# VectorE's chain for dt moved into the first group of the convolution's projection, and its PSUM bank read ahead of the parameters' wait

**Trace summary.** One profiled execution on the slowest core, in us unless ns is written; L12 is line 12 of the kernel. 1 busy time (PEld: TensorE's weight loads), 2 busy tenths in 40 slices (PEclk: granted clock), 3 DMA queues, 4 the chain that ended last, 5 costly groups with the idle time before them and its releaser, 6 DMA issues.

```text
span 2544.4 us, 34125 instructions
## 1 busy us (share of the span) xinstructions
PE 2524.6 (99%) x12345; PEld 2062.7 (81%) x12345; DVE 1587.9 (62%) x2458; ACT 1174.7 (46%) x2120; POOL 325.4 (13%) x256
## 2 busy tenths in 40 slices
PE   8999999999999999999999999999999999999999
PEld 6887887788888888887877888888888777887777
DVE  5745767567777336737676467775345677647765
ACT  6533545434333225336354444333246555565563
POOL 1023302020111001215020101110010001210010
PEclk9999999999999999999999999999999999999999
DMA  5433342333333453452444333333334322332322
GB/s 132 97 80 67 83 91 75 67 99 93 97 99 92 101 111 86 87 82 70 91 84 69 81 95 95 99 98 95 96 84 108 83 60 63 90 96 75 83 59 75
DMA packets 399488, 221.96 MB, mean 87 GB/s; under 512 B 52704, under 2 KB 376320, under 8 KB 399104
## 3 DMA queue, kind: packets, MB, share of 16 engines
q1 hardware_dynamic: 399360, 220.26, 35.6%
HBM read 218.12 MB, written 2.10 MB: 87 GB/s over the span
## 4 chain that ended last, share of the span: by engine, by line
PE 95%; DVE 3%; issue 1%; DMA 1%; ACT 0%; SPq 0%; DVEq 0%; ACTq 0%
PE pg L579 28%; PE pg L581 28%; PE pg L580 28%; PE pm L679 3%; PE pm L2442 1%; DVE w_lo L574 1%; PE pm L2324 1%; PE pm L2416 1%; PE pm L2274 1%; PE pm L2222 1%; PE pm L2456 1%; PE pm L2483 1%; PE pm L2225 0%; PE pm L2205 0%; PE pm L2197 0%
## 5 line engine op out<-in xcount | busy, mean ns | idle before, releaser
L574 DVE TENSOR_TENSOR w_lo<-w_raw,w_hi 128x1024 fp32r<-128x1024 f32 (+3 forms) x440 | 541.5, 1232 | 537.6 <-ACT w_hi L569 536.0
L579 PE MATMUL pg<-h_hi,w_hi 128*128 128x512 f32 x1856 | 738.5, 398 | 5.2 <-DVE arena L1403 4.9
L581 PE MATMUL pg<-h_hi,w_lo 128*128 128x512 f32 x1856 | 724.5, 390 | 0.0
L580 PE MATMUL pg<-h_lo,w_hi 128*128 128x512 f32 x1856 | 724.2, 390 | 0.0
L569 ACT ACTIVATE w_hi<-w_raw 128x1024 fp32r<-128x1024 f32 (+3 forms) x440 | 434.2, 988 | 593.6 <-DMA w_raw<-in_w_in_dram 250.5
L579 PEld LDWEIGHTS pg<-h_hi,w_hi 128*128 128x128 f32 x1856 | 349.4, 188 | 82.6 <-issue 8.8
L581 PEld LDWEIGHTS pg<-h_hi,w_lo 128*128 128x128 f32 x1856 | 349.0, 188 | 73.8
L580 PEld LDWEIGHTS pg<-h_lo,w_hi 128*128 128x128 f32 x1856 | 349.7, 188 | 69.2 <-issue 1.0
L579 PE MATMUL pg<-w_hi,h_hi 128*128 128x512 f32 (+2 forms) x440 | 164.0, 373 | 0.0
L580 PE MATMUL pg<-w_lo,h_hi 128*128 128x512 f32 (+2 forms) x440 | 162.0, 368 | 0.0
L581 PE MATMUL pg<-w_hi,h_lo 128*128 128x512 f32 (+2 forms) x440 | 161.9, 368 | 0.0
(11 more groups left out here) (410 smaller groups left out, 3750.9 us busy)
## 6 DMA issues: line engine op xcount, KB each, us to landing
w_raw<-in_w_in_dram SPq DMA_DIRECT2D x184, 512.0 KB, 4.7
w_raw<-in_ffn_w_up_dram SPq DMA_DIRECT2D x88, 512.0 KB, 3.7
w_raw<-in_w_out_dram SPq DMA_DIRECT2D x32, 512.0 KB, 3.9
w_raw<-in_ffn_w_down_dram SPq DMA_DIRECT2D x32, 512.0 KB, 4.0
w_raw<-in_w_branch_b_dram SPq DMA_DIRECT2D x16, 512.0 KB, 4.0
w_raw<-in_ffn_w_down_dram SPq DMA_DIRECT2D x16, 384.0 KB, 3.3
w_raw<-in_w_branch_a_dram SPq DMA_DIRECT2D x16, 256.0 KB, 2.8
w_raw<-in_w_branch_c_dram SPq DMA_DIRECT2D x16, 256.0 KB, 2.7
```

The costliest lines, as they stand in the source:

```text
L574: nc.vector.tensor_tensor(w_lo[:, s % RAW, 0:n], w_raw[:, s % RAW, 0:n], w_hi[:, s % HI, 0:n].bitcast(F32), ALU.subtract)\
L579: nc.tensor.matmul(dst, l_hi, r_hi, start=start, stop=False)
L580: nc.tensor.matmul(dst, l_hi, r_lo, start=False, stop=False)
L581: return nc.tensor.matmul(dst, l_lo, r_hi, start=False, stop=stop)
```

**Timings so far.**

| | us |
|---|---|
| median of 3 runs (2544.36 to 2546.47) | 2544.59 |
| the profiled execution | 2546.09 |
| its span | 2544.4 |
| PE busy | 2524.6 (99%) |
| VectorE busy | 1587.9 (62%) |
| ScalarE busy | 1174.7 (46%) |
| GpSimd busy | 325.4 (13%) |
| mean granted clock of TensorE, share of 2.4 GHz | 0.998 |

**Computes.**

```python
h = rmsnorm(x, attn_norm_g[layer])
proj = h @ w_in[layer]
gm_u, gm_v, ssm_z, ssm_xbc, ssm_dt, da_q, da_k, da_v, gates = split_cols(proj, IN_SIZES)
...
xbc = jax.nn.silu(causal_dwconv(xbc, conv_w, conv_b))          # 1536 channels, 4 taps
dt = jax.nn.softplus(dt_raw.astype(jnp.float32) + dt_bias.astype(jnp.float32))   # 16 heads x 512
...
a = -jnp.exp(a_log.astype(f32)).reshape(SSM_GROUPS, hpg)
a_cum = jnp.cumsum(dtc * a, axis=2)                             # over each chunk of 128 tokens
xdt = x * dtc[..., None]
...
y = ...                                                         # scan over chunks with a_cum, xdt, B, C
return rmsnorm(y * jax.nn.silu(z), norm_g)
```

**Modification.** In both layers VectorE reads the bank of dt before it waits for the parameters: a copy, then the add of the low part, which frees the bank. The bias is added by an instruction of its own in SBUF after that wait. The chain of L1432 to L1448 becomes two functions: `softplus()` runs in group 0 of the convolution's projection after the split of slab 7 and ahead of the split of slab 8, `dt_sums()` after the split of slab 8 and ahead of that of slab 9. The splits of slabs 19 to 21 now follow each other. ScalarE, PE, GpSimd and SP are unchanged.

```diff
                 lo_ahead(SL["gv"] + 3)
+                dve.wait_ge(S("dt_done"), past("dt_done") + 1)
+                chain(nc.vector.tensor_copy(dt_t, pg[0:SSM_H, UN["dt"] % BANKS, :]))
+                nc.vector.tensor_tensor(dt_t, dt_t, pg[2 * SSM_H:3 * SSM_H, UN["dt"] % BANKS, :], ALU.add).then_inc(bank_free[UN["dt"] % BANKS], 1)
+                unit_left(dve, UN["dt"])
                 dve.wait_ge(S("par_landed"), past("par_landed") + 16 * 15)
                 if l == 0:
                     dve.wait_ge(S("tables_landed"), 16)
-
-                dve.wait_ge(S("dt_done"), past("dt_done") + 1)
-                chain(nc.vector.tensor_scalar(dt_t, pg[0:SSM_H, UN["dt"] % BANKS, :], dt_b[0:SSM_H, :], None, ALU.add))
-                nc.vector.tensor_tensor(dt_t, dt_t, pg[2 * SSM_H:3 * SSM_H, UN["dt"] % BANKS, :], ALU.add).then_inc(bank_free[UN["dt"] % BANKS], 1)
-                unit_left(dve, UN["dt"])
+                chain(nc.vector.tensor_scalar(dt_t, dt_t, dt_b[0:SSM_H, :], None, ALU.add))
                 nc.vector.tensor_scalar(dt_1, dt_t, 0.0, None, ALU.max).then_inc(S("dt_x"), 1)
 
+                def softplus():
+
+                    dve.wait_ge(S("dt_exp"), past("dt_exp") + 1)
+                    chain(nc.vector.tensor_scalar(dt_z, dt_e, 2.0, None, ALU.add))
+                    chain(nc.vector.reciprocal(dt_z, dt_z))
+                    chain(nc.vector.tensor_tensor(dt_z, dt_z, dt_e, ALU.mult))
+                    chain(nc.vector.tensor_tensor(dt_e, dt_z, dt_z, ALU.mult))
+                    chain(nc.vector.tensor_scalar(dt_p, dt_e, 1.0 / 15, None, ALU.mult))
+                    for c in (13, 11, 9, 7, 5, 3):
+                        chain(nc.vector.scalar_tensor_tensor(dt_p, dt_p, 1.0 / c, dt_e, ALU.add, ALU.mult))
+
+                def dt_sums():
+
+                    chain(nc.vector.scalar_tensor_tensor(dt_p, dt_p, 1.0, dt_z, ALU.add, ALU.mult))
+                    chain(nc.vector.scalar_tensor_tensor(dt_t, dt_p, 2.0, dt_1, ALU.mult, ALU.add))
+
+                    dve.wait_ge(S("a_exp_ready"), past("a_exp_ready") + 1)
+                    chain(nc.vector.tensor_scalar(dt_p, dt_t, a_exp[0:SSM_H, :], -1.0, ALU.mult, ALU.mult))
+                    for c in range(TT):
+                        cs = slice(c * P, (c + 1) * P)
+                        nc.vector.tensor_tensor_scan(ac_keep[:, cs], ones[0:SSM_H, :].broadcast_to([SSM_H, P]), dt_p[:, cs], 0.0, ALU.mult, ALU.add).then_inc(S("dt_ready"), 1)
 
                 def xbc(it):
 
                     s, u = SL["xbc"] + 4 * it, UN["xbc"] + 4 * it
                     for j in range(3):
                         lo_ahead(s + j)
+                        if it == 0 and j == 0:
+                            softplus()
+                        if it == 0 and j == 1:
+                            dt_sums()
                     for j in range(4):
...
                 for it in (1, 2):
                     xbc(it)
 
-                dve.wait_ge(S("dt_exp"), past("dt_exp") + 1)
...
                 lo_ahead(SL["z"])
...
                 lo_ahead(SL["z"] + 1)
...
                 lo_ahead(SL["z"] + 2)
```

More of the change, by code:

```diff
@@ L1429, in _ @@
                     xbc(it)
-                dve.wait_ge(S("dt_exp"), past("dt_exp") + 1)
[L1432 to L1435, removed]
                 lo_ahead(SL["z"])
-                chain(nc.vector.tensor_scalar(dt_p, dt_e, 1.0 / 15, None, ALU.mult))
-                for c in (13, 11, 9, 7, 5, 3):
-                    chain(nc.vector.scalar_tensor_tensor(dt_p, dt_p, 1.0 / c, dt_e, ALU.add, ALU.mult))
                 lo_ahead(SL["z"] + 1)
[L1441 to L1448, removed]
                 lo_ahead(SL["z"] + 2)
```

**Forecast.** PE's matmul sequence was taken to set the pace, with time gained where PE stops and lost where VectorE brings a slab's low part late. 2546.09 - 12.0 + 5.8 = 2539.9 us, range 2536.5 to 2542.5 (forecast's own 2539 to 2541).

**Outcome.** Change in run time: -0.21%.

| | median, us | runs |
|---|---|---|
| kernel before | 2545.45 | 15 |
| kernel after | 2540.07 (2539.32 to 2541.37) | 15 |

The ratio is 0.9979, with a 95% interval from 0.9971 to 0.9987: faster by 0.21%, and the interval reaches to both sides of the 0.2% line. The profiled executions stand 6.0 us apart, 2546.09 before and 2540.09 after (spans 2544.4 and 2538.4).

What follows compares the result with a forecast made beforehand.

Steps and rivals of the forecast that it cites:

- Part 1, the bank: Layer 0, PE's wait for dt's bank: goes away with the clock loss behind it, gain 6.55 us; nothing in layer 1.
- Part 2, the sums: End of z's first half, PE's waits for dt's sums go: gain 3.5 us in layer 0, 1.96 in layer 1.
- Part 3, the lateness: Slabs 8 and 11, the moved chain makes VectorE's splits late: cost 2.72 us in layer 0, 3.07 in layer 1.
- The clock at the new waits: Waits at slabs 8 and 11: no clock fall taken; bounds nothing and 1.56 us each.
- Rival (b): Clock falls at the new waits for low parts: 2540.4 or 2540.9 us, up to 2543.0; chance 27%.
- (a): The moved chain costs PE less: 2534.1 us, or about 2537 if half the lateness is absorbed; chance 12%.
- (c): dt's bank not freed in time, PE still stops at 45.9: 2546.4 us if 6.55 are lost again; chance 4%.
- (d): Layer 0's parameters land late, delaying Exp, softplus() and slab 8: slower, 2550.5 us for a landing at 61; chance 4%.

Runs made afterwards that it cites:

- The bank alone: Kernel before with only dt's bank read ahead of the parameters' wait, the chain left behind the convolution: 2540.58 us, ratio 0.9974; run again 2538.2, ratio 0.9969.
- the second job: Later job that repeated the bank's early read without the moved chain (2538.2 us) beside the whole change (2540.19); the kernel before had 2546.83 there.
- The cut version: Whole change, but softplus() cut after its fourth instruction, with slab 8's split between the two halves: 2540.42 us, ratio 0.9977 to the kernel before.
- its repetition: The whole change, unaltered, run again in a later job: 2540.19 us, ratio 0.9975 to the kernel before.
- the chain alone: Kernel before with softplus() and dt_sums() moved to group 0, the bank still read behind the parameters' wait: 2544.82 us, ratio 0.9994.

**Why the prediction came out as it did.**

The time, 2540.07 against 2539.9, and its build-up came out near the forecast. The sum starts from the profiled execution before, and with the sizes that the traces show (6.55 for the bank, 1.87 twice and 1.56 for the sums, less 2.70 and 3.08) it gives 6.1 us, where the two profiled executions differ by 6.0. By its steps:

- **Part 1, the bank: right.** The copy took 0.67 us, less than the 0.74 taken from L1402, the bank was free at 44.78 and the matmul ran at 45.43. The bank alone measured 6.2 us (and 8.6 in the second job, where its interval reaches from 4.8 to 11) against 6.55. ScalarE's Exp came no later: the bias is added by 49.65 and the max made by 50.10, and ScalarE took up dt only at 50.94.
- **Part 2, the sums: right in kind, a little too large.** The waits are gone, but PE's transposes start 0.32 us behind the last matmul and not one step, 0.23, so a layer gains 1.87 and not 1.96. PE after, in order of time:

```profile
130.99 0.39 PE L581 MATMUL pg<-h_hi,w_lo 128*128 128x512 f32 x1
131.31 0.42 PE L679 MATMUL pm<-c_pack,arena 16*128 16x16 f32 x4
```

- **Part 3, the lateness: right, to 0.03 us.** softplus() took 9.98 us for 9.97. With the group's first matmul at 41.33 and 168 steps of 0.2267 slab 11 of layer 0 was due at 79.42 and began at 82.12, 2.70 us late for 2.72; layer 1, from 964.48, 3.08 late for 3.07. Waits of 1.51 and 1.88 at slab 8 are the predicted 1.5 and 1.9; the second ones are 0.72 where I had 0.9, for the most part because the matmuls behind the first wait start 0.12 us later than in step.
- **The clock at the new waits: nothing, as taken.** Rival (b) did not come up in the profiled execution, nor in that of the second job.
- **Rivals:** (a) is refuted by the four waits, (c) by the matmul at 45.43, (d) by Exp, which ended at 53.49. The cut version shows besides that putting slab 8 ahead of half of the chain absorbs none of the lateness.
- **What missed is the reference level.** I took the median of three runs, 2544.59, as one fall of the clock below the profiled execution, and the gain against it as 4.7 us. The 15 runs have a median of 2545.45, so the gain is 5.4 us, 0.21%, just across the line that I gave 53% to stay within. The sum takes off the two falls that the profiled execution had (1.50 and 1.56 us); how often the other runs of the kernel before have them was a half sentence in the chances and no term of the sum.

Of the gain of the whole change the bank alone is enough to explain all. The chain's move removes two waits of 1.9 us and the falls behind them and costs 5.8 us of lateness, and the runs cannot tell its net from zero. It pays clearly once VectorE's work between Exp and slab 11 is cut by the 3.1 us that it is too long: with `dt_sums()` moved out the kernel goes to 2534.2.

**What to carry to other kernels.**

When a chain of small instructions is moved ahead of hand-placed work, add up everything that the engine has until it next goes idle, and compare it with the due time of each item in between: here cutting the chain finer only moved the lateness to the next item, and taking work out of that stretch removed it. Two changes that gain apart can eat each other's cover; here PE's stop at the bank had hidden the chain in one layer. A term that appears in some executions only, such as a fall of the clock behind a wait, belongs into the sum with its frequency, and a median of three runs does not show it.

**What the runs showed of the hardware.**

A wait of 1.8 us of PE ahead of small transposes was followed by a fall of the granted clock in some executions and not in others: of six such waits in three executions (one before, two of the bank alone) four had a fall (0.83 to 0.87 in a 10 us stretch). The Trainium skill (TensorE: Matmul & The Clock Gate, "What's actually happening") calls the monitor that sets the clock free-running and says that it does not reset when a kernel starts. The scatter of these six waits agrees with that. The eight waits of 0.7 to 1.9 us ahead of full matmuls in the kernel after and its repetition had no fall: the granted clock is 1.00 in every stretch of 10 us around them. The stop of 4.9 us at the bank before, and that of 4.6 us in the chain alone, also stand ahead of full matmuls, and the clock behind both was 0.83 (50 to 60 us). So a fall does not need small matmuls behind the wait; whether they make the difference at 1.8 us was not tried.
